# Sample attention: the output's turn and the keys' emptying put earlier in each engine's order

## What was changed

Three places move, and no instruction is added or dropped. ScalarE empties the next step's keys ahead of this step's exponent, where before it did so behind it. VectorE copies the finished output ahead of the step's `s_first`, and copies the transposed output into `mixA` between `s_first` and `s_second`; before, both stood behind `s_second`. TensorE transposes the output right behind the step's scores, ahead of the next keys' and of the probabilities' transposes; before, it did so behind them.

```diff
             kt_evac(0)
             for y in range(17):
+                if y < 15:
+                    kt_evac(y + 1)
                 if y < 16:
                     act.wait_ge(s_max, y + 1)
                     act.activation(scs[:, y % 2, :], scs[:, y % 2, :], ACT.Exp, scale=-1.0, bias=st_[:, y % 2, 0:1], accum_out=st_[:, y % 2, 1:2]).then_inc(s_exp, 1)
-                if y < 15:
-                    kt_evac(y + 1)
                 if y >= 1:
                     pt_evac(y - 1)
...
                 dve.tensor_copy(osb[:, s % 2, :], ps[:, 3, 0:64]).then_inc(o_ready, 1)
+
+            def s_mix(s):
                 dve.wait_ge(oT_mm, s + 1)
...
             for y in range(19):
+                done = y >= 4 and y % 2 == 0
+                if done:
+                    s_out((y - 4) // 2)
                 if y < 16:
                     s_first(y)
+                if done:
+                    s_mix((y - 4) // 2)
+                if y < 16:
                     s_second(y)
-                if y >= 4 and y % 2 == 0:
-                    s_out((y - 4) // 2)
...
                 if y < 16:
                     s_scores(y)
-                if y < 15:
-                    s_kt(y + 1)
-                if 1 <= y < 17:
-                    s_pt(y - 1)
                 if y >= 4 and y % 2 == 0:
                     s = (y - 4) // 2
                     pe.wait_ge(o_ready, s + 1)
                     if s:
                         pe.wait_ge(oT_evac, s)
                     pe.transpose(ps[0:64, 3, 256:384], osb[:, s % 2, :], ident).then_inc(oT_mm, 1)
+                if y < 15:
+                    s_kt(y + 1)
+                if 1 <= y < 17:
+                    s_pt(y - 1)
                 if 2 <= y < 18:
                     s_pv(y - 2)
```

## What the kernel has to compute

```python
s_s = jnp.einsum('btgrd,btgksd->btgrks', q, ks).astype(jnp.float32) * SCALE + bias_s
p_s = masked_softmax(s_s.reshape(b, tq, g, r, k_top * SEL_BLOCK), mask_s)
o_s = jnp.einsum('btgrm,btgmd->btgrd', p_s.astype(vs.dtype),
                 vs.reshape(b, tq, g, k_top * SEL_BLOCK, d)).astype(jnp.float32)
...
s_w = jnp.einsum('btgrd,bkgd->btgrk', q, kw).astype(jnp.float32) * SCALE + bias_w
p_w = masked_softmax(s_w, mask_w[None, :, None, None, :])
o_w = jnp.einsum('btgrk,bkgd->btgrd', p_w.astype(vw.dtype), vw).astype(jnp.float32)
o = (gate[:, :, 0, :, :, None] * o_c + gate[:, :, 1, :, :, None] * o_s
     + gate[:, :, 2, :, :, None] * o_w)
```

## Where the time went without the edit

| | before |
|---|---|
| median of 3 runs | 3071.65 us (3064.86 to 3078.56) |
| profiled execution: its time, its span | 3062.52 us, 3060.7 us |
| TensorE (PE) busy in the span | 2956.1 us, 97% |
| granted TensorE clock, mean of the span | 0.987 |
| stretch of 909 to 945 us (36 us): PE busy | 27.38 us |
| the same stretch: VectorE (DVE), ScalarE (ACT) busy | 13.80 us, 15.05 us |
| the same stretch: granted clock, rate of the transfers | 0.91, 182 GB/s |

### One profiled run, no edit

How to read it: one execution, slowest core, us unless ns; L and a number is a source line. 1 busy time by engine, 2 the same in 40 slices (tenths; PEclk the granted TensorE clock), 3 DMA queues, 4 the chain that set the end, 5 groups by cost and what they waited for, 6 DMA issues and landing times.

```text
span 3060.7 us, 57686 instructions
## 1 busy us (share of the span) xinstructions
PE 2956.1 (97%) x22362; PEld 2772.7 (91%) x22362; DVE 1104.7 (36%) x1949; ACT 1014.4 (33%) x1987; POOL 1124.7 (37%) x910
## 2 busy tenths in 40 slices
PE   8999999988988989989999999999999999999998
PEld 7999977777955669988999999999999999999998
DVE  3144421017345761244222222222222243434444
ACT  4122222235345672244222222222222233434433
POOL 2444323334011224444444444444444444344343
PEclk9999999997999999999999999999999999999999
DMA  7333343341555005433222222222222222222234
GB/s 193 82 82 82 90 121 97 83 122 28 109 179 112 2 28 170 138 102 96 82 82 82 82 82 82 82 82 81 81 82 82 82 83 85 81 82 82 83 111 142
DMA packets 386421, 285.39 MB, mean 93 GB/s; under 512 B 96146, under 2 KB 322546, under 8 KB 384993
## 3 DMA queue, kind: packets, MB, share of 16 engines
q1 hardware_dynamic: 384190, 279.05, 32.2%
q10 hardware_dynamic: 2112, 4.72, 0.4%
HBM read 259.98 MB, written 31.97 MB: 95 GB/s over the span
## 4 chain that ended last, share of the span: by engine, by line
PE 89%; ACT 4%; DVE 3%; issue 3%; POOL 1%; DMA 0%; POOLq 0%; ACTq 0%; DVEq 0%; PEldq 0%
PE ps L2434 17%; PE ps L1820 15%; PE ps L1822 15%; PE ps L1821 15%; PE ps L2332 7%; PE ps L1880 3%; PE ps L1881 3%; PE ps L1882 3%; PE ps L2299 1%; ACT scores_p L1009 1%; PE ps L2265 1%; ACT pT_prompt L1020 1%; PE ps L2089 1%; PE ps L2090 1%; PE ps L2091 1%
## 5 line engine op out<-in xcount | busy, mean ns | idle before, releaser
L1762 POOL TENSOR_TENSOR w_lo<-w_raw,w_hi 128x512 fp32r<-128x512 f32 x572 | 741.1, 1296 | 1104.1 <-ACT w_hi L1118 626.7
L1820 PE MATMUL ps<-hT_hi,w_hi 128*128 128x288 f32 x3520 | 1048.9, 298 | 1.0 <-DVE hT_lo L1181 0.6
L1821 PE MATMUL ps<-hT_lo,w_hi 128*128 128x288 f32 x3520 | 1041.9, 296 | 0.0
L1822 PE MATMUL ps<-hT_hi,w_lo 128*128 128x288 f32 x3520 | 1038.3, 295 | 0.0
L1822 PEld LDWEIGHTS ps<-hT_hi,w_lo 128*128 128x128 f32 x3520 | 665.9, 189 | 0.0
L1820 PEld LDWEIGHTS ps<-hT_hi,w_hi 128*128 128x128 f32 x3520 | 662.5, 188 | 3.1 <-DVE hT_lo L1181 0.8
L1821 PEld LDWEIGHTS ps<-hT_lo,w_hi 128*128 128x128 f32 x3520 | 663.6, 189 | 0.0
L1118 ACT ACTIVATE w_hi<-w_raw 128x512 fp32r<-128x512 f32 x328 | 208.3, 635 | 814.0 <-PE ps L1822 814.0
L1693 POOL TENSOR_TENSOR w_lo<-w_raw,w_hi 128x512 fp32r<-128x512 f32 x176 | 233.1, 1324 | 415.4 <-ACT w_hi L783 415.4
L783 ACT ACTIVATE w_hi<-w_raw 128x512 fp32r<-128x512 f32 x258 | 163.0, 632 | 610.4 <-PE ps L1822 229.6
L766 DVE TENSOR_TENSOR act_lo<-ffn_act_T,act_hi 128x576 fp32r<-128x576 f32 x172 | 219.3, 1275 | 316.0 <-ACT act_hi L759 315.9
(11 more groups left out here) (384 smaller groups left out, 3575.9 us busy)
## 6 DMA issues: line engine op xcount, KB each, us to landing
w_raw<-in_ffn_w_gate SPq DMA_DIRECT2D x172, 256.0 KB, 2.8
w_raw<-in_ffn_w_up SPq DMA_DIRECT2D x172, 256.0 KB, 2.8
w_raw<-in_ffn_w_down SPq DMA_DIRECT2D x172, 256.0 KB, 3.0
w_raw<-in_w_in SPq DMA_DIRECT2D x144, 256.0 KB, 2.8
w_raw<-in_w_out SPq DMA_DIRECT2D x64, 256.0 KB, 3.1
w_raw<-in_w_in SPq DMA_DIRECT2D x64, 128.0 KB, 2.7
cmp_rows<-in_cache_kv SPq DMA_DIRECT2D x64, 128.0 KB, 3.1
kv_rows<-in_cache_kv SPq DMA_DIRECT2D x32, 256.0 KB
```

The costliest lines, as they stand in the source:

```text
L1762: pool.tensor_tensor(w_lo[:, u % 2, :], w_raw[:, u % 4, :], w_hi[:, u % 2, :].bitcast(F32), ALU.subtract).then_inc(lo_done, 1)
L1820: pe.matmul(o, W[0], X[0], start=(k == 0), stop=False)
L1821: pe.matmul(o, W[0], X[1], start=False, stop=False)
L1822: i = pe.matmul(o, W[1], X[0], start=False, stop=(k == KT - 1))
```

## Measured

Run time went down by 0.5%.

The change takes 3050.64 us, median of ten runs (3035.07 to 3056.95), against 3064.48 us for ten runs of the kernel before (3058.79 to 3078.56). The medians differ by 13.8 us. The ratio of the runs is 0.995, 95% interval 0.9935 to 0.9964: 15 us less, between 11 and 20. In a second series of ten runs the change stood at 0.9958 (0.994 to 0.9975) of before.

The account below looks back on a forecast made before the run. The stage was taken as bound by waits passing round TensorE, ScalarE and VectorE, none full. 11 us off for six pairs, 2 us back at the last load, perhaps 1 us at the first steps: about 10 us, 3061 us (3053 to 3069).

Parts of the forecast that it names:

- 2 us were taken back: At the last load, 7.64 us long with TensorE waiting 2.48 us: earlier values cannot hurry it, so 2 us less gain.
- The waits named: TensorE's idle times in two steps: 1.26 us output copy, 0.63 us mix copy, 0.38 us keys' emptying; the change removes them.
- two steps take 7.91 us: In the stage's steps: 10.18 us less the waits of 1.26, 0.63 and 0.38 us leaves 7.91 us for two steps.
- Two limits so close: In the stage's steps: 7.91 us without the waits and 7.86 us by loads alone; with handovers, about 8.3 us.
- six pairs: Some six pairs of steps in the stage, each 1.9 us shorter, 11 us in all.
- the 5.31 us of one load: A window load, released at 919.98 and landed by 925.29; used to limit two steps to 7.86 us by loads alone.
- The rival forecast: All loads take 7.64 us, two steps 10.19 us, no gain, 2 us lost at the last load: near 3074 us; no chance given.
- The first steps gain 1 us: At the stage's first steps: a possible gain of 1 us.
- The keys' emptying ahead of the exponent is worth 0.38 us in two steps: In two steps: emptying the keys while VectorE still adds the bias removes TensorE's 0.38 us wait behind the exponent.
- The gain of about 10 us reaches the end: Behind the stage: what follows starts earlier and stays bound by TensorE, so about 10 us reaches the end.
- The time, 3061 us: The whole kernel's predicted time, 3061 us, with a range of 3053 to 3069.

Follow-up runs that it names:

- the kernel before with small loads: The kernel before the change, with the loads of steps 5 to 15 cut to 16 of 128 partitions: 3065.49 us, ratio 0.9988.

## Looking back

### Why the prediction was right and where it failed

The main cause is the output's turn. Before, TensorE's transpose of a finished output, VectorE's copy ahead of it and the copy into the mix stood behind a step's exponent and division, so in every second step the values waited for a chain of three engines. Put ahead of that chain, they pass under the scores' bias and under the keys' and the probabilities' transposes. With the output's move alone the kernel took 3050.88 us, 0.9949 of before (0.9931 to 0.9967), all of the change's 0.995; with the keys' earlier emptying alone it took 3066.79 us, 1.0012 of before (0.9993 to 1.0031), no gain.

Two terms of the forecast failed most. At the last load of keys, 2 us were taken back, which left a loss of 0.1 us for the two steps around it; they gained 3.9 us. And the gain was taken off 3071.65 us, where ten runs of the kernel before have 3064.48 us.

Point by point:

- *The waits named are the right ones, and the change removes them.* Right. The waits of 1.26, 0.63 and 0.38 us in two steps are gone, and the steps are held by loads instead.
- *With the three waits gone two steps take 7.91 us.* Too long. With the loads from step 5 on cut to an eighth they take 7.21 us, with no idle time of TensorE in them. Of the 0.70 us between them, 0.16 us is a wait for a load that was left in, and 0.13 us a slip: the two steps that were measured hold the second turn's wait of 1.39 us and not the first's of 1.26. The rest is not traced.
- *Two limits so close, with handovers, give 8.3 us, 1.9 us off for each of six pairs.* The mechanism held, and its size was off. The first five of the six pairs of steps, in two traces, took 7.8 to 10.1 us, mean 8.8, so 1.4 us off each and 6.8 us for the five, not 9.5. The mis-sized term is the 5.31 us of one load, taken from a kernel in which two loads came in 10.18 us. In the faster loop those that TensorE waited for, ahead of the last one, took 5.3 to 7.6 us, mean 6.4; with the 2.55 us from keys to values that makes 8.9 us, near the 8.8. TensorE waits 9.6 and 10.2 us for loads in the two traces of the change, against 3.7 and 5.0 before. The rival forecast, that all loads would slow to 7.64 us and take the whole gain, did not come true. The Trainium skill's page "DMA: Bandwidth & Descriptors", section "Measured (HBM→SBUF, 128 partitions, SWDGE, issued from GpSimd)", has 6.15 us for a transfer of 1 MB; as an estimate, that and the 2.55 us from keys to values make 8.70 us. The mean of 8.8 us lies near it, though single loads here took 5.3 to 8.2 us.
- *The last load is as late as before, so 2 us must be taken back.* This step failed. Its premise held in the traces of the change: the load took 7.64 and 9.61 us before, 7.95 and 8.16 us after, and TensorE waited 2.48 and 4.45 us for it before, 2.20 and 2.39 us after. The conclusion did not hold: the pair of steps that holds it went from 13.01 and 15.90 us to 10.43 and 10.63 us, a gain of 3.9 us in the mean where the forecast had a loss of 0.1. Of this, 0.6 us was gained before the load had landed. About 1.0 us is the order, by an estimate from the rows at full clock: before, the output's turn stood behind the keys that wait for the load, and in the change it passes during the wait. The other 2.3 us or so is the clock: in both traces of before TensorE ran the work behind this wait at 1.2 GHz, in both of the change at 2.4. That the change kept the clock up there is not shown; in both its traces the clock fell some 8 us later, at the stage's end, and the work right behind the stage took 4.05 and 1.70 us longer than before. Nor is the load bound to be late: with the output's move alone it landed in at most 5.95 us, TensorE did not wait for it, and the pair took 8.38 us (one trace).
- *The first steps gain 1 us.* About right: up to the scores of step 3, 1.5 us (17.72 and 15.97 us before, 16.10 and 14.67 after). The stage's end, from the scores of step 15 on, gave 0.9 us back (7.19 us in both traces before, 8.65 and 7.54 after), which was not forecast.
- *The keys' emptying ahead of the exponent is worth 0.38 us in two steps.* Wrong for this kernel. Beside the output's move it turns waits for keys into waits for loads: with the output's move alone TensorE waited 5.6 us for keys and 4.0 for loads in the stage, with both moves 1.4 and 9.6 us. Without the output's move it delays the exponent by 0.5 us and with it the output's copy, and the wait for that copy grows from 1.0 to 1.6 us to 2.08 us.
- *The gain of about 10 us reaches the end.* The stage's gain is 9.7 and 12.8 us in two pairs of traces, mean 11.3. That the forecast sum came out near it is luck: the loads took more than forecast and the last pair gained where a loss was forecast (1.5 + 6.8 + 3.9 - 0.9 = 11.3). The traced executions differ by 5.57 and 11.08 us, which is the stage's gain less the 4.05 and 1.70 us that the lower clock cost right behind it. The whole time fell by 15 us (11 to 20) and by 13 us (8 to 18) in two series; 11.3 lies in both intervals. Whether the further 2 to 4 us are more than scatter is open.
- *The time, 3061 us.* This term failed too: 10.4 us too high, and 7.2 us of that is its start. The gain was taken off the median of three runs, 3071.65 us, where ten runs of the same kernel, these three among them, have 3064.48 us and 25 later ones 3066.89 us. Three runs that lie 14 us apart do not fix a level to 7 us. The other 3.2 us is the gain, 13.8 us by the medians where 10.65 was taken off.

### What to carry to other kernels

Where engines run in order, look for finished work that stands behind a chain it does not need, and for what it keeps waiting; put it right behind the instruction that makes it ready, ahead of anything that may wait for a load, so that it passes inside that wait (here worth about 1.0 us at the last load, by estimate). Moving one instruction earlier on one engine can make the next one on it later: the keys' earlier emptying brought no gain where the delayed exponent still led to the bottleneck. And when a loop gets faster, take its loads' time from the faster rate, not from the slow kernel's trace.

### What the runs showed of the hardware

The time of one kernel goes with TensorE's granted clock: the ten runs of the change reach from 3035.07 us at a mean clock of 0.993 to 3056.95 us at 0.985, a spread wider than the gain. A long wait for a load can be followed by work at the lower clock, and is then paid twice. In the second trace of before the last load was waited for 4.45 us, and the work behind it ran at the lower level (1.2 GHz); timeline of TensorE:

```profile
933.34 1.97 PE L2178 MATMUL ps<-con,kv_rows 128*128 128x128 f32 x8 [4.45 <-DMA kv_rows<-in_cache_win_kv]
935.10 1.06 PE L2203 MATMUL ps<-con,scores_s 128*128 128x128 f32 x4
```

The same transposes of keys take 1.09 us at 2.4 GHz, those of the probabilities 0.60 us. The Trainium skill's page "TensorE: Matmul & The Clock Gate", section "HAM oscillation — how this bites in real kernels", describes this: a wait for a transfer throttles the array, and the work behind it starts cold. This trace agrees, with 1.97 us for 1.09. In the first trace of before the clock fell a little behind the wait of 2.48 us (keys' transposes 1.09 us, the probabilities' 0.97). The waits of 2.00 to 2.39 us in the two traces of the change had no such consequence, as the 1.09 and 0.60 us behind them show. And in the kernel before with small loads TensorE fell to the lower level where it waited for no load, only 1.6 us for the output and 0.63 us for its copy (keys' transposes 1.97 us behind them). So what brings the clock down in this stage is not settled by these runs.
